# Recurrence gates as pairs of 64-row products, with four half-height sigmoids for each block of channels

### What is the reference?

```python
xb = xc.reshape(b, s, N_RNN_BLOCKS, RNN_BLOCK)            # 8 blocks of 64 channels
r = jax.nn.sigmoid((jnp.einsum('bsni,nij->bsnj', xb, w_r).reshape(b, s, c) + b_r))
i = jax.nn.sigmoid((jnp.einsum('bsni,nij->bsnj', xb, w_i).reshape(b, s, c) + b_i))
log_a = -LRU_C * r * jax.nn.softplus(-lru_lambda)
a = jnp.exp(log_a)
u = jnp.sqrt(-jnp.expm1(2.0 * log_a)) * i * xc
_, hs = lax.associative_scan(combine, (a, u), axis=1)
return hs * jax.nn.gelu(gate)
```

### Which lines change?

Each 64-channel block's weights of both gates stand side by side in one 64 x 128 weight. One product with 64 rows of input then gives both gates of that block on the two halves of the output's partitions. The two blocks of a group lie on the two halves of TensorE's rows and write two PSUM buffers. For the second block the gates are in the opposite order, so for gate `r` the sigmoid reads each block's result on the partitions where it is wanted, and for gate `i` it reads one half of the partitions and writes the other. Each sigmoid over 128 partitions becomes two over 64. The weights need no zeros, so their memset goes, and the copy of a group's weights is half as wide.

```diff
-        gate_w = sb("gate_w", [P, CT, 2, P])
-        gate_cur = sb("gate_cur", [P, 2, P])
+        gate_w = sb("gate_w", [P, CT, P])
+        gate_cur = sb("gate_cur", [P, P])
...
-            pool.memset(gate_w[:, :, :, :], 0.0).then_inc(ident0, 1)
-            pool.wait_ge(ident0, 3)
+            pool.wait_ge(ident0, 2)
...
-                    half = slice(64 * b, 64 * b + 64)
-                    pool.dma_start(gate_w[half, :, g, half],
+                    at = QK * (g if b == 0 else 1 - g)
+                    pool.dma_start(gate_w[QK * b:QK * b + QK, :, at:at + QK],
...
-                pool.tensor_copy(gate_cur[:, :, :], gate_w[:, bass.ds(t, 1)].rearrange("p o g j -> p (o g) j")).then_inc(cur_ready, 1)
+                pool.tensor_copy(gate_cur[:, :], gate_w[:, bass.ds(t, 1)].rearrange("p o j -> p (o j)")).then_inc(cur_ready, 1)
...
-                link(act.activation(r_sb[:, :], ps_t[0][:, :, :].rearrange("p a n -> p (a n)"), ACT.Sigmoid,
-                                    bias=chan[:, bass.ds(t + 20, 1)]))
-                act.activation(i_sb[:, :], ps_t[1][:, :, :].rearrange("p a n -> p (a n)"), ACT.Sigmoid,
-                               bias=chan[:, bass.ds(t + 24, 1)]).then_inc(gates_read, 1)
+                halves = [slice(0, QK), slice(QK, P)]
+                for b in range(2):
+                    ins = act.activation(r_sb[halves[b], :], ps_t[b][halves[b], :, :].rearrange("p a n -> p (a n)"),
+                                         ACT.Sigmoid, bias=chan[halves[b], bass.ds(t + 20, 1)])
+                link(ins)
+                for b in range(2):
+                    ins = act.activation(i_sb[halves[b], :], ps_t[b][halves[1 - b], :, :].rearrange("p a n -> p (a n)"),
+                                         ACT.Sigmoid, bias=chan[halves[b], bass.ds(t + 24, 1)])
+                ins.then_inc(gates_read, 1)
...
-                for g in range(2):
-                    for h in range(2):
-                        last = pe.matmul(ps_t[g][:, h, :], gate_cur[:, g, :], conv_x[:, h * HALF:(h + 1) * HALF],
+                for h in range(2):
+                    for b in range(2):
+                        rows = slice(QK * b, QK * b + QK)
+                        last = pe.matmul(ps_t[b][:, h, :], gate_cur[rows, :], conv_x[rows, h * HALF:(h + 1) * HALF],
                                          start=True, stop=True)
```

More of the change, by code:

```diff
@@ L242, in _ @@
             act.dma_start(norm_w[:, :], io["mix_norm_w"][0].partition_broadcast(P)).then_inc(norm_w_in, 16)
-            act.wait_ge(ident0, 3)
+            act.wait_ge(ident0, 2)
             link(act.activation(stat[:, 1, 0:1], eps[:, 0:1], ACT.Sqrt))
```

### What does the profiler show before the change?

The page is one execution under the profiler, slowest core; times in us unless marked ns, Lnnn a source line. Parts: engine busy times, 40 slices in busy tenths (PEclk is TensorE's granted clock), DMA queues, the critical chain, the costliest instruction groups (busy, mean ns, idle before and its releaser), DMA issues.

```text
span 1112.9 us, 15704 instructions
## 1 busy us (share of the span) xinstructions
PE 1055.9 (95%) x5257; PEld 866.3 (78%) x5257; DVE 861.1 (77%) x1238; ACT 724.7 (65%) x956; POOL 135.9 (12%) x158
## 2 busy tenths in 40 slices
PE   3999999999888899999999999999999999999995
PEld 2888777777667688888888888888888888888872
DVE  5411266661998877768999999999999999999996
ACT  6312366652887622235887888888788888878863
POOL 1000000011000100002151211112121111212010
PEclk8999999999999899999999999999999999999998
DMA  7121111100040374466989999999999999999798
GB/s 244 54 76 39 38 38 38 38 1 1 2 154 1 100 266 152 152 241 272 395 349 409 406 390 380 390 377 386 386 379 387 378 387 382 393 383 376 287 387 313
DMA packets 58793, 273.32 MB, mean 246 GB/s; under 512 B 13088, under 2 KB 23488, under 8 KB 38272
## 3 DMA queue, kind: packets, MB, share of 16 engines
q1 hardware_dynamic: 49264, 255.20, 59.7%
q0 software_dynamic: 9344, 17.06, 4.1%
q10 hardware_dynamic: 144, 0.52, 0.1%
HBM read 255.97 MB, written 33.55 MB: 260 GB/s over the span
## 4 chain that ended last, share of the span: by engine, by line
PE 60%; DVE 4%; DMA 1%; ACT 1%; issue 0%; SPq 0%; DVEq 0%; POOLq 0%; ACTq 0%
PE ps_moe L69 18%; PE ps_moe L71 18%; PE ps_moe L73 18%; PE ps_moe L1495 2%; PE ps_moe L1540 1%; PE ps_moe L1278 1%; DVE w_lo L1460 1%; DVE qkvT L2002 1%; DVE wout_lo L1062 1%; PE ps_moe L1268 1%; DMA y_second<-y_d 0%; DMA y_d<-y_sb,entries 0%; PE ps_moe L1291 0%; PE ps_moe L1261 0%; PE ps_moe L1982 0%
## 5 line engine op out<-in xcount | busy, mean ns | idle before, releaser
L1460 DVE TENSOR_TENSOR w_lo<-qkvT,w_hi 128x1024 fp32r<-128x1024 f32 x192 | 223.9, 1225 | 3.0 <-ACT w_hi L1456 0.6
L1456 ACT ACTIVATE w_hi<-qkvT 128x1024 fp32r<-128x1024 f32 x192 | 192.5, 1057 | 13.3 <-PE ps_moe L73 13.3
L69 PE MATMUL ps_moe<-w_hi,x_hi 128*128 128x512 f32 x520 | 163.6, 396 | 1.2 <-DVE x_lo L1513 1.1
L71 PE MATMUL ps_moe<-w_lo,x_hi 128*128 128x512 f32 x520 | 160.9, 391 | 0.0
L73 PE MATMUL ps_moe<-w_hi,x_lo 128*128 128x512 f32 x520 | 160.4, 390 | 0.0
L1460 DVE TENSOR_TENSOR w_lo<-gate_up,w_hi 128x1024 fp32r<-128x1024 f32 x128 | 148.2, 1226 | 2.1 <-ACT w_hi L1456 0.4
L1456 ACT ACTIVATE w_hi<-gate_up 128x1024 fp32r<-128x1024 f32 x128 | 126.5, 1056 | 4.9 <-PE ps_moe L73 4.9
L73 PEld LDWEIGHTS ps_moe<-w_hi,x_lo 128*128 128x128 f32 x520 | 97.6, 188 | 21.1
L71 PEld LDWEIGHTS ps_moe<-w_lo,x_hi 128*128 128x128 f32 x520 | 97.6, 188 | 21.0
L69 PEld LDWEIGHTS ps_moe<-w_hi,x_hi 128*128 128x128 f32 x520 | 95.1, 188 | 19.5 <-DVE x_lo L1513 1.3
L69 PE MATMUL ps_proj<-hT_hi,k_parts 128*128 128x512 f32 x256 | 84.4, 401 | 1.6 <-DVE hT_lo L356 1.6
(11 more groups left out here) (269 smaller groups left out, 1838.2 us busy)
## 6 DMA issues: line engine op xcount, KB each, us to landing
qkvT<-in_w_exp_gate SPq DMA_DIRECT2D x32, 1024.0 KB, 8.6
qkvT<-in_w_exp_up SPq DMA_DIRECT2D x32, 1024.0 KB, 15.4
gate_up<-in_w_exp_gate SPq DMA_DIRECT2D x32, 1024.0 KB, 8.7
gate_up<-in_w_exp_up SPq DMA_DIRECT2D x32, 1024.0 KB, 15.4
qkvT<-in_w_exp_down SPq DMA_DIRECT2D x16, 2048.0 KB, 15.4
down<-in_w_exp_down SPq DMA_DIRECT2D x16, 2048.0 KB, 15.4
w_raw<-in_w_in SPq DMA_DIRECT2D x10, 1024.0 KB, 5.2
hn_d<-qkvT SPq DMA_DIRECT2D x16, 512.0 KB, 3.7
```

The costliest lines, as they stand in the source:

```text
L69: nc_mm(o, lh, rh[h], start=start, stop=False)
L71: nc_mm(o, lh, rl[h], start=False, stop=False)
L1456: act.activation(two(w_hi, r), raw_unit(u, par), ACT.Copy).then_inc(q.split_high, 1)
L1460: dve.tensor_tensor(two(w_lo, r), raw_unit(u, par), two(w_hi, r).bitcast(F32), ALU.subtract).then_inc(q.split_low, 1)
```

### What were the times without the change?

| what | value |
|---|---|
| median of 3 runs | 1114.28 us |
| the profiled execution, span | 1112.9 us |
| PE busy | 1055.9 us (95%) |
| DVE busy | 861.1 us (77%) |
| ACT busy | 724.7 us (65%) |
| gate products, program line 528 | 32 records, 592 ns median, first at 129.7 us, last at 208.3 us |
| sigmoids, lines 276 and 278 | 4 each, 1118 ns median |
| idle of PE ahead of the score products (line 89) on VectorE's split of the keys (line 449) | 0.4 us, once |

### What happened to the run time?

About level: a run takes 0.29% more time than it did.

The changed kernel takes 1118.20 us (median of 7 runs, 1117.27 to 1119.24) beside 1114.72 us of the kernel before (7 runs): 3.5 us slower, ratio 1.0029 with a 95% interval of 1.0018 to 1.0040. The prediction said 1116.3 us.

The account below looks back on a forecast made before the run. TensorE set the pace, but the lengthened chain from gates through sigmoids, recurrence and convolution was to overtake it. Delays of 1.2 + 0.0 + 1.0, about +2 us, gave 1116.3 us, range 1113.2 to 1119.2.

Parts of the forecast that it names:

- The products: Gate products on TensorE: paired 64-row passes overlap, five steps instead of eight, 1.35 us less a group, 5.4 us in all.
- The sigmoids: Gate sigmoids on ScalarE: time follows the 1024 columns, not partitions, so two more add about 2.1 us a group.
- The chain overtakes TensorE: Second group: gates wait for the chain through sigmoids, recurrence and convolution, and come about 1.2 us later than before.
- The last group: After the fourth group: first attention scores, which already waited 0.4 us for VectorE, come another 1.0 us later.
- Groups three and four: TensorE waits for the convolution, early table load and shorter products give back 1.1 to 1.3 us; spacing unchanged within 0.1 us.
- the forecast's +2: Whole kernel: the sum 1.2 + 0.0 + 1.0, about 2 us slower than before.
- Everything behind shifts: Everything after the first attention scores moves rigidly by the stage's loss, about +2 us.
- The other side: Half-height sigmoids take half the time, TensorE keeps most of its 5.4 us: 1110 us; any faster outcome had chance 0.11.

### Why was the prediction right in direction and too small?

**The cause.** The changed kernel is 3.5 us slower (1118.20 beside 1114.72 us) because its four half-height sigmoids lengthen a chain that had about 1 us of slack: gate products, sigmoids, recurrence, convolution of the next group, next gate products. With the split sigmoids alone the kernel took 1121.08 us, with the paired products alone 1110.96, beside 1114.63 before. (The kernel with the paired products alone feeds its sigmoids a mixture of the gates; it is read for its time.) So the products save and the sigmoids cost more than they save.

**The products, right.** The forecast was five steps in place of eight and 1.35 us less TensorE work a group. Eight passes went from 3.59 to 1.99 us, and where nothing waits the groups come every 23.90 us and not 25.21: 1.31 us less. The Trainium skill says in TensorEngine Tiling (Array Packing), section Key Properties, that different tiles of the array can run matmuls in parallel; by that, these pairs should overlap, and the trace agrees with its 1.99 us.

**The sigmoids, right.** The forecast was that an instruction costs by its 1024 columns, not by its partitions. A sigmoid over 64 partitions takes 1112 ns, one over 128 took 1118, and the tanh came 2.2 us later after the gates, where 2.1 was forecast. The two that read one half of the partitions and write the other take as long as the two that stay on one half (2.24 us a pair), so crossing is not what costs. The Trainium skill, ScalarE: Activation LUTs, section What ACT_TABLE_LOAD costs, states a time by elements in a lane; an estimate from its figures (280 ns and 0.833 ns for each of 1024) is 1133 ns, near the trace.

**The chain overtakes TensorE, right.** The second group's gates were forecast 1.2 us later in their turn (the forecast's own 2.1 us less 1.0 us of slack gives 1.1) and came 1.12 us later (26.33 against 25.21), behind a wait of 2.36 us.

**The last group, right in number, by luck.** The first attention scores were forecast another 1.0 us later behind the fourth group's gates, because shorter products and an early table load would give back the rest of the 2.1 us. They came 1.04 us later (26.33 against 25.29), but not for that reason: the table load still stood right ahead of the sigmoids, behind ScalarE's split of the value weights, and this split waits for the convolution and not for the gate products. The sigmoids came 5.19 us after the gates' start, not 6.32, because ScalarE had emptied the projection tile that stands ahead of the split while the gates waited for the convolution.

**Groups three and four, wrong.** The forecast was that TensorE would wait at each group from then on, that the table load would be done ahead of the gates, and that the third and fourth group would come as often as before within 0.1 us. They came 0.33 and 1.11 us later in their turn, and that is the missing 1.4 us: from the first gates to the first scores the changed kernel lost 3.60 us (104.51 against 100.91), where the terms of the forecast add up to 2.2. TensorE waited at the second group and at the fourth but not at the third. Behind the 2.36 us of idle time the granted clock fell to its lower level (0.80, then 0.50 in the next 4.7 us), so the second group's own eight passes took 2.42 us and not 1.99, the projection tiles behind them were slower, and TensorE reached the third group when its convolution had just ended. Without a wait there, the third group's first sigmoid stood behind its table load again (3.47 us after the gates' start; 2.46 at the second group), and nothing of the 2.1 us was given back. With nine needless products on TensorE in place of most of the idle time at the second and fourth group the clock stayed at 1.00, TensorE waited 0.96 us at the third group, and this stage lost 1.98 us and not 3.60. That is the forecast's +2, but not its terms: beside the kernel before the third group came 0.27 us sooner, the fourth 0.73 us later and the scores 0.41 us later, where the needless products held up the fourth gates by some 0.65 us, which moves that much from the last distance to the one before it. That kernel shows the cause in the stage, in two traces. Its whole time does not show it: 1118.23 us, beside 1118.21 us of the changed kernel on the same chip (intervals of the ratio to the kernel before 1.0014 to 1.0036 and 1.0019 to 1.0043).

**Everything behind shifts, right as far as seen.** From the first gates to the first scores the changed kernel loses 3.6 us, and as a whole 3.5.

**The other side.** That half-height sigmoids take half the time did not happen. What the faster products can give shows only when the chain is broken: with a second convolution buffer, the last projection tile emptied ahead of the last gelu and the first scores one value tile later, the changed kernel takes 1111.23 us, 4.4 us less than the kernel before beside it (ratio 0.9958; 3.5 us less on a second chip), while the kernel before with the same moves stays where it was (1.0006).

### What carries over to other kernels?

When an engine that sets the pace gets less work, look up how much slack the chain behind it has before counting the gain: here 1.0 us of slack stood against 1.3 us saved and 2.1 us added. Splitting a sigmoid by partitions doubled its cost on ScalarE here (four of 1112 ns in place of two of 1118), so a layout that saves TensorE passes and asks for half-height reads must have that time free. A move that shortens one chain can lengthen another through a buffer that it frees later, so follow every signal of the instructions that are passed.

### What did the runs show of the hardware beyond what was expected?

- In this stage a wait of TensorE was paid for twice where the clock fell behind it. After 2.36 us of idle time the granted clock was 0.80 and then 0.50 in the next 4.7 us, and after the 2.12 us ahead of the fourth group in a second trace of the changed kernel it was 0.58. After 1.11 us in the kernel with the split sigmoids alone it was 1.00. No idle time between 1.11 and 2.12 us was tried here.
- A slower clock can hide a wait: at the third group the trace shows no wait, and yet that group came 0.33 us later in its turn than before, and its sigmoids had lost the 1.0 us that the wait at the second group gave them. The pace of the groups tells more than the list of waits.
